# Decoder layer on eight cores: down-projection waits per chunk, transposes one group later, input rows loaded one at a time, last tiles finished by VectorE

### What does this kernel compute?

```python
x = layer_norm(ALPHA * x + 0.5 * swiglu_ffn(x, w1_gate, w1_up, w1_down), ln1_g, ln1_b)
u = x @ w_in + b_in
attn_out = sliding_window_attention_with_sinks(q, k, v, sinks)     # window 128, 16 heads of 64
conv_out = conformer_conv_group(conv_in, dw_w, dw_b, ln_g, ln_b)    # GLU, 31 taps, LayerNorm, silu
x = layer_norm(ALPHA * x + (concatenate([attn_out, conv_out]) @ w_out + b_out), ln2_g, ln2_b)
x = layer_norm(ALPHA * x + 0.5 * swiglu_ffn(x, w2_gate, w2_up, w2_down), ln3_g, ln3_b)

def swiglu_ffn(x, w_gate, w_up, w_down):
    return (jax.nn.silu(x @ w_gate) * (x @ w_up)) @ w_down
```

### What was edited?

- Each down group waits for the products of its last two chunks just ahead of the matmuls that read them; ahead of the first group only the third-last chunk is waited for.
- A finished tile is turned after the third quarter of the next tile (first feed-forward; it was after the second), or after its fourth quarter (output projection; it was after the third). The affine passes move along. The last tile of the output projection is turned after `up 0 0`.
- The 9 loads of residual rows start one by one, each after `up` of one more chunk j (2 to 10). They all started after `up` of chunk 1.
- In the second feed-forward's last block VectorE finishes tiles 1 to 7 over the whole width, its two passes put after the first and the second addition of the next tile; tile 8 is split at column 1536 between VectorE and ScalarE with GpSimd, with two writes to `y`. The down groups there use 8 banks (6 before).

```diff
@@ -24,6 +24,7 @@
...
 HC = 1060
+YS = 1536
@@ -345,6 +346,8 @@
...
                 for c in range(nb):
+                    if c >= nb - 2:
+                        PE.wait_ge(prod, (F.f, BLOCK0[fb] + c, len(F.groups) - 1))
                     i = e.matmul(bank[b][:, :], hT[F.f][:, c, col:col + 128], w[:, c, :], start=(c == 0), stop=(c == nb - 1))
@@ -368,8 +371,7 @@
...
                         ffn_group(F, "up", j, g)
-                    j_end, g_end = todo[-1]
-                    PE.wait_ge(prod, (F.f, j_end, g_end))
+                    PE.wait_ge(prod, (F.f, BLOCK0[fb] + BLOCKS[fb] - 3, len(F.groups) - 1))
                     if fb < 3:
@@ -378,8 +380,8 @@
...
                             for q in range(4):
-                                down_group(F, fb, q, t, 6)
-                                if F.f == 1 and n > 0 and q == 1:
+                                down_group(F, fb, q, t, 6 if F.f == 1 else 8)
+                                if F.f == 1 and n > 0 and q == 2:
                                     turn(1, F.last_tiles[n - 1])
@@ -565,8 +567,8 @@
...
                     out_part(t, q, 0, 16, (2 * n + q - 2) % 6, True, True)
-                    if q == 2 and t > 1:
-                        turn(2, t - 1)
+                if t > 1:
+                    turn(2, t - 1)
@@ -577,9 +579,9 @@
...
                 ffn_group(FFN2, "gate", 0, 0)
+                ffn_group(FFN2, "up", 0, 0)
                 turn(2, 8)
-                ring["n"] = 1
-                for kind, j, g in (("up", 0, 0), ("gate", 1, 0), ("up", 1, 0)):
+                for kind, j, g in (("gate", 1, 0), ("up", 1, 0)):
                     ffn_group(FFN2, kind, j, g)
@@ -629,12 +631,12 @@
...
                         tile_square(2 * F.f - 1, t, q, (down, (F.f, 3, q, t)))
-                        if F.f == 1 and n > 0 and q == 1:
+                        if F.f == 1 and n > 0 and q == 2:
                             affine(1, tiles[n - 1], xb, tiles[n - 1] * 128, C_LN1G, C_LN1B)
                     tile_root(2 * F.f - 1, t)
-                    if F.f == 2:
-                        ACT.wait_ge(small, (3, t, "nmr"))
-                        yn_a.by(e.activation(r[:, t, 1280:D], r[:, t, 1280:D], AF.Identity, bias=st[:, t, 13:14], scale=st[:, t, 12:13]), t)
+                if F.f == 2:
+                    ACT.wait_ge(small, (3, 8, "nmr"))
+                    yn_a.by(e.activation(r[:, 8, YS:D], r[:, 8, YS:D], AF.Identity, bias=st[:, 8, 13:14], scale=st[:, 8, 12:13]), 8)
@@ -737,9 +739,9 @@
...
                     tile_square(2, t, q, (outp, (t, q)))
-                    if q == 2 and t > 1:
-                        affine(2, t - 1, M, (t - 2) * 128, C_LN2G, C_LN2B)
                 tile_root(2, t)
+                if t > 1:
+                    affine(2, t - 1, M, (t - 2) * 128, C_LN2G, C_LN2B)
             silus(FFN2, FFN2.order[0:1], 0)
@@ -849,7 +851,7 @@
...
                     add_down(FFN1, 3, q, t)
-                    if n > 0 and q == 1:
+                    if n > 0 and q == 2:
                         p = FFN1.last_tiles[n - 1]
@@ -1015,14 +1017,15 @@
...
                     add_out(t, q)
-                    if q == 2 and t > 1:
-                        affine(2, t - 1, M, (t - 2) * 128, C_LN2G, C_LN2B)
                 tile_stats(2, t, (outp, (t, 3)))
                 tile_norm(2, t, n)
-            affine(2, 8, M, 7 * 128, C_LN2G, C_LN2B)
+                if t > 1:
+                    affine(2, t - 1, M, (t - 2) * 128, C_LN2G, C_LN2B)
...
             def residual2(j, g):
+                if (j, g) == (0, 0):
+                    affine(2, 8, M, 7 * 128, C_LN2G, C_LN2B)
                 if 2 <= j < 10:
@@ -1041,15 +1044,27 @@
...
                             add_down(FFN2, fb, q, t)
-            for n, t in enumerate(FFN2.last_tiles):
+            def last_mean(t, n):
+
+                DVE.wait_ge(row_in[0], ("g", 3))
+                yn_v.by(e.scalar_tensor_tensor(r[:, t, 0:n], r[:, t, 0:n], st[:, t, 14:15], rowG2[:, 0:n], ALU.add, ALU.mult), (t, 0))
+
+            def last_root(t, n):
+
+                DVE.wait_ge(row_in[2], ("b", 3))
+                DVE.wait_ge(yn_v, (t, 0))
+                yn_v.by(e.scalar_tensor_tensor(r[:, t, 0:n], r[:, t, 0:n], st[:, t, 12:13], rowB2[:, 0:n], ALU.mult, ALU.add), (t, 1))
+
+            for t in FFN2.last_tiles:
                 for q in range(4):
                     add_down(FFN2, 3, q, t)
+                    if t > 1 and q == 0:
+                        last_mean(t - 1, D)
+                    if t > 1 and q == 1:
+                        last_root(t - 1, D)
                 tile_stats(3, t, (down, (2, 3, 3, t)))
-                DVE.wait_ge(row_in[0], ("g", 3))
-                yn_v.by(e.scalar_tensor_tensor(r[:, t, 0:1280], r[:, t, 0:1280], st[:, t, 14:15], rowG2[:, 0:1280], ALU.add, ALU.mult), (t, 0))
-                DVE.wait_ge(row_in[2], ("b", 3))
-                DVE.wait_ge(yn_v, (t, 0))
-                yn_v.by(e.scalar_tensor_tensor(r[:, t, 0:1280], r[:, t, 0:1280], st[:, t, 12:13], rowB2[:, 0:1280], ALU.mult, ALU.add), (t, 1))
+            last_mean(8, YS)
+            last_root(8, YS)
@@ -1161,13 +1176,12 @@
...
             ffn(FFN2, 2)
-            for t in FFN2.last_tiles:
-                POOL.wait_ge(yn_a, t)
-                POOL.wait_ge(row_in[0], ("g", 3))
-                yn_p.by(e.tensor_tensor(r[:, t, 1280:D], r[:, t, 1280:D], rowG2[:, 1280:D], ALU.mult), (t, 0))
-                POOL.wait_ge(row_in[2], ("b", 3))
-                POOL.wait_ge(yn_p, (t, 0))
-                yn_p.by(e.tensor_tensor(r[:, t, 1280:D], r[:, t, 1280:D], rowB2[:, 1280:D], ALU.add), (t, 1))
+            POOL.wait_ge(yn_a, 8)
+            POOL.wait_ge(row_in[0], ("g", 3))
+            yn_p.by(e.tensor_tensor(r[:, 8, YS:D], r[:, 8, YS:D], rowG2[:, YS:D], ALU.mult), 0)
+            POOL.wait_ge(row_in[2], ("b", 3))
+            POOL.wait_ge(yn_p, 0)
+            yn_p.by(e.tensor_tensor(r[:, 8, YS:D], r[:, 8, YS:D], rowB2[:, YS:D], ALU.add), 1)
@@ -1176,8 +1190,7 @@
...
             for i in range(9):
-                if i == 0:
-                    SP.wait_ge(mm, ("up", 1, 1, 2))
+                SP.wait_ge(mm, ("up", 1, 2 + i, 0))
                 r_in[i].by(e.dma_start(out=r[:, i, :], in_=xr_d[i * 128:(i + 1) * 128, :]), "x")
@@ -1230,11 +1243,14 @@
...
             row_in[2].by(e.dma_start(out=rowB2[:], in_=rowsrc(6)), ("b", 3))
-            for t in FFN2.last_tiles:
-                SP.wait_ge(yn_p, (t, 1))
+            for t in range(1, 8):
                 SP.wait_ge(yn_v, (t, 1))
                 y_out.by(e.dma_start(out=y[(t - 1) * 128:t * 128, :], in_=r[:, t, :]), t)
-            SP.wait_ge(y_out, 8)
+            SP.wait_ge(yn_v, (8, 1))
+            y_out.by(e.dma_start(out=y[7 * 128:, 0:YS], in_=r[:, 8, 0:YS]), 8)
+            SP.wait_ge(yn_p, 1)
+            y_out.by(e.dma_start(out=y[7 * 128:, YS:D], in_=r[:, 8, YS:D]), 9)
+            SP.wait_ge(y_out, 9)
...
         act_program()
```

### Where does the old version spend its time?

How to read it: one execution, slowest core, us unless ns; L and a number is a source line. 1 busy time by engine, 2 the same in 40 slices (tenths; PEclk the granted TensorE clock), 3 DMA queues, 4 the chain that set the end, 5 groups by cost and what they waited for, 6 DMA issues and landing times.

```text
span 2526.0 us, 33302 instructions; the slowest of 8 cores (2519.8 to 2526.0 us)
## 1 busy us (share of the span) xinstructions
PE 2352.9 (93%) x13114; PEld 1206.0 (48%) x13256; DVE 702.1 (28%) x1350; ACT 429.7 (17%) x1048; POOL 217.9 (9%) x325
## 2 busy tenths in 40 slices
PE   6999999999999999979888498999999999999995
PEld 3555456545654565444555244444444444444442
DVE  0001211121112111677563236342210220021036
ACT  0000000000000001527553226100000000000023
POOL 2000000000000000000122100000000001000014
PEclk9999999999999999999998799999999999999998
DMA  8962146314631364053435550674156307524622
GB/s 140 234 114 51 26 73 113 67 23 70 114 69 23 55 109 88 1 147 58 94 77 107 97 133 1 124 119 100 26 95 116 65 17 123 96 40 70 110 71 100
DMA packets 50984, 212.13 MB, mean 84 GB/s; under 512 B 5776, under 2 KB 8848, under 8 KB 42640
## 3 DMA queue, kind: packets, MB, share of 16 engines
q0 software_dynamic: 38448, 165.30, 38.5%
q1 hardware_dynamic: 12384, 44.70, 5.4%
HBM read 360.51 MB, written 14.75 MB: 149 GB/s over the span
## 4 chain that ended last, share of the span: by engine, by line
PE 82%; DMA 5%; DVE 5%; issue 3%; ACT 3%; POOL 1%; SPq 0%; DVEq 0%; ACTq 0%; POOLq 0%
PE ps L334 49%; PE ps L348 23%; PE ps L544 3%; PE ps L511 3%; DMA xb<-xT 1%; DMA H<-scr 1%; PE ps L416 1%; DMA scr<-hch 1%; ACT junk L614 1%; DMA wring<-w1u 1%; PE ps L502 1%; ACT e L665 1%; PE ps L359 1%; DMA wring<-w1g 1%; DVE stt L892 1%
## 5 line engine op out<-in xcount | busy, mean ns | idle before, releaser
L334 PE MATMUL ps<-xb,wring 128*128 128x384 bf16 x4096 | 669.5, 327 | 8.5 <-DMA wring<-w1g 5.8
L334 PE MATMUL ps<-M,wring 128*128 128x512 bf16 x2759 | 605.6, 379 | 3.0
L334 PEld LDWEIGHTS ps<-xb,wring 128*128 128x128 bf16 x4096 | 401.4, 98 | 276.4 <-issue 12.8
L348 PE MATMUL ps<-dring,hT 128*128 128x512 bf16 x2265 | 497.0, 379 | 9.5 <-DVE hT L771 7.2
L771 DVE TENSOR_TENSOR hT<-sil,ps 128x384 bf16<-128x384 f32 (+1 forms) x220 | 133.5, 608 | 1147.6 <-PE ps L334 1109.7
L334 PEld LDWEIGHTS ps<-M,wring 128*128 128x128 bf16 x2816 | 275.5, 98 | 332.0
L605 ACT ACTIVATE sil<-ps 128x384 f32<-128x384 f32 (+1 forms) x220 | 117.1, 533 | 1664.6 <-PE ps L334 1664.5
L348 PEld LDWEIGHTS ps<-dring,hT 128*128 128x128 bf16 x2312 | 225.8, 98 | 280.4 <-issue 9.0
L788 DVE SCALAR_TENSOR_TENSOR r<-ps,r 128x512 f32<-128x512 f32 x272 | 185.5, 689 | 392.1 <-PE ps L348 389.0
L348 PE MATMUL ps<-dlast,hT 128*128 128x512 bf16 x664 | 147.4, 379 | 9.1 <-DVE r L788 5.8
L511 PE MATMUL ps<-xb,wring 128*128 128x352 bf16 x768 | 125.2, 324 | 0.0
(11 more groups left out here) (120 smaller groups left out, 1095.8 us busy)
## 6 DMA issues: line engine op xcount, KB each, us to landing
wring<-w1g POOLq DMA_DIRECT2D x44, 512.0 KB, 6.5
wring<-w1u POOLq DMA_DIRECT2D x44, 512.0 KB, 7.2
wring<-w2g POOLq DMA_DIRECT2D x44, 512.0 KB, 6.6
wring<-w2u POOLq DMA_DIRECT2D x44, 512.0 KB, 6.8
wring<-win POOLq DMA_DIRECT2D x26, 512.0 KB, 6.2
dring<-w1d POOLq DMA_DIRECT2D x8, 1408.0 KB, 14.8
dring<-w2d POOLq DMA_DIRECT2D x8, 1408.0 KB, 15.7
r<-xr SPq DMA_DIRECT2D x9, 1024.0 KB, 36.6
```

The lines of the kernel that those rows point to most:

```text
L334: i = e.matmul(bank[b][:, 0:n], w[:, k, :], xsrc[F.f][:, k, t0:t0 + n], start=(k == 0), stop=(k == KC - 1))
L348: i = e.matmul(bank[b][:, :], hT[F.f][:, c, col:col + 128], w[:, c, :], start=(c == 0), stop=(c == nb - 1))
```

### How fast was the old version?

| what | value |
|---|---|
| median of 3 runs | 2530.74 us (2529.6 to 2746.66) |
| the profiled execution | 2527.07 us, span 2526.0 us |
| spans of the 8 cores | 2519.8 to 2526.0 us |
| granted clock of TensorE, per core | 0.979 to 0.982 |
| TensorE busy | 2352.9 us, 93% |
| VectorE / ScalarE / GpSimd busy | 28% / 17% / 9% |
| chain that ended last, TensorE's share | 82% |
| TensorE waiting at L334 for the up weights (w1u) | 1.8 us in 1 wait |
| TensorE waiting to turn, xn1a / xn1b (first feed-forward) | 2.7 us in 5 / 2.5 us in 4 |
| one pass of VectorE over a whole tile (L829, 128x2048) | 2344 ns |
| ScalarE, square of one quarter (L614) | 0.63 us, and 0.19 us to read the sum |
| one down group of 10 matmuls in the last block | 2.16 us (40 matmuls of one tile: 8.63 us) |

### Did it help?

Change in run time: -1.7%.

The kernel after took 2487.49 and 2487.65 us beside 2529.60 and 2530.74 us of the kernel before; the ratio is 0.9833, with a 95% interval of 0.981 to 0.9857. It is 1.67% faster.

What follows compares the result with a forecast made beforehand. TensorE was taken to bound the kernel nearly everywhere, VectorE only in the last eight tiles; 9 + 7 + 9 + 3.5 + 5 = 33.5 us took 2530.7 to about 2497 us, range 2485 to 2511 us.

Steps and rivals of the forecast that it cites:

- Down groups: Down groups of both feed-forwards: the eight waits for the last product, 9.6 us, all go; counted as 9 us.
- The wait in the last block: Second feed-forward's last block: the down group's wait (1.2 us) going only starts VectorE earlier.
- Residual rows: First block's weights, late by 5.8 and 1.8 us after nine loads started together: spacing the loads gains 7 us.
- Turns at the output projection: Output projection: one more group of 16 matmuls (3.45 us) exceeds the longest wait (2.3 us); about 9 us go.
- Turns of the first feed-forward: First feed-forward's turns: 5.2 us of waits stand there, of which 3.5 us go.
- tile 0's own turn (1.2 us) stays: First feed-forward: the wait at tile 0's turn remains at 1.2 us.
- Last tiles: Second feed-forward's last tiles: VectorE's 10.37 us a tile becomes about 10.1, 2 us in all; with the last tile's end, 5 us.
- the last tile's end: End of the last tile: it moves more than the other tiles; GpSimd's 4.9 us on 768 columns become about 3.3 on 512.
- The other side: Passes cost 3 us a tile over eight tiles, spaced rows delay nine chunks' weights by 3 us: 2548 us; slower 0.02.

### Why the prediction had the places right and the gain too small

The kernel became 1.67% faster (ratio 0.9833, interval 0.981 to 0.9857) because waits of TensorE, which sets the time of nearly every stage, were taken away: 14.6 us at the output projection's turns, 10.0 us at the down groups, 8.7 us at the first block's weights and 1.5 us at the first feed-forward's turns. A further 4.1 us came from the last tiles, where VectorE sets the time. These are differences of stages, the timeline cut at the first matmul of each, in the mean of the 8 cores. The prediction named these five places and summed them to 33.5 us, 2497 us; the executions took 2487.5 us, and the mean span of the 8 cores fell by 40.3 us. What failed is the price: it took a listed wait at its length or less, and for one turn it took the wait to stay as it was.

- Down groups, 9 us forecast: that the last product would be there before the matmul that needs it, was right. Alone the change of these waits gave a ratio of 0.9962, 9.6 us, and no wait was left; the stages gave 10.0 us for 9.6 us listed. The wait in the last block, which the forecast discounted, counted whole.
- Residual rows, 7 us forecast from two listed waits for weights (5.8 and 1.8 us): mis-sized. Alone, the spaced loads gave 8.9 us (ratio 0.9965; the stage 8.7). TensorE's waits for those weights were 6.3 us in the mean of the cores; behind the longer ones (2.8 and 3.0 us on core 0) its granted clock fell to 0.50, and 16 matmuls took 4.19 us instead of 2.8. About 1.8 us of the gain in the mean is this clock, by the estimate that each of three waits is listed 0.16 us short. Each load now lands in 10.1 us (36.6 when nine started together).
- Turns at the output projection, about 9 us forecast: the term that was off most. Alone, the later turns gave 14.6 us in their stages (ratio 0.9937). That one more group would hide the wait was right. But the list of waits, 1.17 us a turn, counts from the modelled end of a 379 ns matmul that in a stream would overlap the next one by 0.16 us, and leaves out a gap of 0.29 us inside the turn, where TensorE waited for the second half of the tile. From turn to turn the time fell by 1.61 us (9.41 to 7.80). The forecast also took 9 of the listed 10.6 us, for no reason that a row gave, and on three cores the clock fell behind the first turn, which is 0.6 us in the mean.
- Turns of the first feed-forward, 3.5 us forecast: the step that failed is "tile 0's own turn (1.2 us) stays". Its wait grew to 3.0 us on all eight cores, and the clock fell to 0.51 behind it (core 2): the last block won 4.8 us, and the q products behind it lost 3.3. Against the kernel with only the down groups' waits changed (92.3 us for the last block and 33.4 for the first q products) the two stages together won 1.5 us (87.5 + 36.6). The reason is the order of the queues: the gain and offset pass of the tile before, which moved back with its turn, now lies ahead of tile 0's last addition on VectorE (0.64 us later) and ahead of its last square on ScalarE, so that the statistics wait 2.16 us for it (0.97 before). With tile 8's turn alone put back, tile 0's wait fell to 1.17 us, but tile 8's rose to 2.1 us and nothing was won (124.3 beside 124.1 us). The 3.5 us were also less than the 5.2 us listed minus 1.2, without a reason. No run has the first feed-forward's turns changed alone.
- Last tiles, 5 us forecast: 4.1 us measured, by putting the old end back (97.1 us instead of 93.0). VectorE's time for a tile fell from 10.37 to 10.08 us, as forecast (about 10.1), since the wait ahead of the statistics shrank by 0.4 us while the two passes take 4.7 us instead of 4.45; up to the last tile's statistics this gave 2.4 us. The mis-sized step is the last tile's end: GpSimd's two instructions on 512 columns were put at about 3.3 us and took 4.5, beside passes of VectorE, so that only 1.6 us came there instead of about 3, most of it from a smaller last write.
- The other side, spaced loads that hold up weights and later passes that cost VectorE 3 us a tile, didn't happen: in the kernel with the spaced loads alone, 1024 matmuls ran without a wait, and VectorE's tiles became shorter.

Of the whole, some 6 us is neither in the list of waits nor at the end: the listed waits that went sum to 28.7 us (9.6 + 10.6 + 6.3 + 2.2), and their stages gave 34.8 us. The measured parts add up to 38.9 us; the remaining 1.4 of the mean span's 40.3 us fall to stages that vary between executions, and no run ties them to the change.

The Trainium skill, "TensorE: Matmul & The Clock Gate", section "What's actually happening", says that the array runs at 1.2 or 2.4 GHz and that idleness puts it back to the lower one. By that rule the trace agrees: 0.50 behind the wait of 3.04 us, 1.00 behind those of 1.17.

### What carries over to other kernels?

Where TensorE is the bound, a listed wait can be worth more than its length, and the timeline tells by how much. Here a listed 1.17 us was worth 1.61 at a turn: 0.16 us by which the last matmul's end would overlap its successor, and 0.29 us of a second wait inside a step that takes its input in halves. At the down groups a listed 1.2 us was worth 1.2 to 1.3. Behind waits of 2 to 3 us there was in many cases a stretch at half clock besides. When a step is moved later in one queue, read what it is now ahead of in the other queues: here a 2.9 us pass moved behind the third quarter took back two thirds of what moving it had won. And look at the wait of the last item of a pipeline by itself: in the first feed-forward it has one group of 16 matmuls between its last down group and its turn, while the others have three groups of the next tile.

### What did the runs show of the hardware?

- A wait of about the same length may or may not bring the half clock. Behind the wait of 2.34 us at the output projection's first turn three of eight cores lost 1.5 us in the kernel before and six of eight in the kernel with the spaced loads; behind waits of 2.1 us (tile 8 turned as before) six cores read 0.50 and two 1.00. Behind 2.99 us (tile 0 in the kernel after) all eight lost some 1 to 1.8 us, and behind the waits of 1.2 and 1.5 us at the turns none did: the granted clock behind them read 1.00 on every core.
- Transposes of bfloat16 128 x 128 in a stream take 56 ns each (16 in 0.89 us from the first one to the next matmul).
- GpSimd's two tensor_tensor instructions on 512 columns took 1.94 and 2.59 us beside VectorE's passes, on 768 columns 2.06 and 2.86: a third fewer columns made them only 8% shorter. (The profile's spans of GpSimd are rough; that it finished only 0.5 us sooner behind the statistics says the same.)
- Stages that TensorE bounds and that hold no wait over 2 us repeat to 0.4 us between cores and executions; the whole span varies by 8 us between cores of one execution, mostly for one stage, attention and convolution. Cutting the timeline by stages told parts of 4 us apart where intervals of the whole time overlapped.
